# Storing two 2 MB state outputs in 16-row parts between weight loads instead of whole behind the last load

**Profile.** How to read it: one execution, slowest core, us unless ns; L and a number is a source line. 1 busy time by engine, 2 the same in 40 slices (tenths; PEclk the granted TensorE clock), 3 DMA queues, 4 the chain that set the end, 5 groups by cost and what they waited for, 6 DMA issues and landing times.

```text
span 1000.4 us, 13628 instructions; the slowest of 8 cores (997.3 to 1000.4 us)
## 1 busy us (share of the span) xinstructions
PE 845.2 (84%) x5638; PEld 445.2 (45%) x5638; DVE 294.0 (29%) x593; ACT 241.7 (24%) x378; POOL 285.2 (29%) x440
## 2 busy tenths in 40 slices
PE   7899999999999999999989765766677667759674
PEld 5667666666666666666653211221122122212111
DVE  3651545454544154545444130000000000000012
ACT  3233444344424253445331011000000000000000
POOL 1326252625352425252502011222222222300001
PEclk8999999999999999999999988899988999888798
DMA  8999999999999999999999999999999999999998
GB/s 269 333 342 332 330 341 341 334 336 331 343 334 334 344 335 338 338 338 340 330 323 343 335 338 351 337 344 343 340 343 332 340 347 337 344 343 341 338 339 307
DMA packets 35389, 335.84 MB, mean 336 GB/s; under 512 B 4032, under 2 KB 5120, under 8 KB 6400
## 3 DMA queue, kind: packets, MB, share of 16 engines
q1 hardware_dynamic: 35040, 333.92, 98.2%
q10 hardware_dynamic: 288, 1.06, 0.4%
HBM read 329.90 MB, written 5.06 MB: 335 GB/s over the span
## 4 chain that ended last, share of the span: by engine, by line
PE 59%; DMA 36%; DVE 3%; SPq 1%; issue 1%; ACT 0%; DVEq 0%; ACTq 0%
PE acc L742 30%; DMA w_more<-in_weights 26%; DMA w_raw<-in_weights 10%; PE grp L753 8%; PE grp L754 7%; PE grp L755 7%; PE turned L774 2%; PE ssd L861 1%; PE ssd L831 1%; PE ssd L851 1%; DVE x L1144 1%; PE ssd L798 0%; SPq L646 0%; DVE w_low L1058 0%; DVE dt_steps L1088 0%
## 5 line engine op out<-in xcount | busy, mean ns | idle before, releaser
L753 PE MATMUL grp<-x_pack,w_high 128*128 128x258 f32 x640 | 186.3, 291 | 0.0
L754 PE MATMUL grp<-x_pack,w_high 128*128 128x258 f32 x640 | 182.4, 285 | 0.0
L755 PE MATMUL grp<-x_pack,w_low 128*128 128x258 f32 x640 | 180.5, 282 | 0.0
L1387 POOL TENSOR_TENSOR w_low<-w_raw,w_high 128x384 fp32r<-128x384 f32 x81 | 108.8, 1351 | 232.4 <-ACT w_high L909 232.4
L742 PE MATMUL acc<-w_raw,x 128*36 128x512 f32 (+1 forms) x480 | 120.8, 651 | 50.7 <-DMA w_raw<-in_weights 46.5
L742 PE MATMUL acc<-w_raw,x_back 128*50 128x512 f32 x704 | 163.2, 598 | 0.0
L753 PEld LDWEIGHTS grp<-x_pack,w_high 128*128 128x128 f32 x640 | 120.8, 189 | 27.6 <-issue 24.6
L755 PEld LDWEIGHTS grp<-x_pack,w_low 128*128 128x128 f32 x640 | 122.6, 192 | 0.0
L754 PEld LDWEIGHTS grp<-x_pack,w_high 128*128 128x128 f32 x640 | 121.7, 190 | 0.0
L909 ACT ACTIVATE w_high<-w_raw 128x1024 fp32r<-128x1024 f32 x81 | 85.4, 1066 | 134.6 <-PE grp L755 86.8
L1058 DVE TENSOR_TENSOR w_low<-w_raw,w_high 128x640 fp32r<-128x640 f32 x81 | 75.1, 937 | 92.9 <-ACT w_high L909 92.1
(11 more groups left out here) (215 smaller groups left out, 787.2 us busy)
## 6 DMA issues: line engine op xcount, KB each, us to landing
w_raw<-in_weights SPq DMA_DIRECT2D x190, 1024.0 KB, 13.4
w_raw<-in_weights SPq DMA_DIRECT2D x15, 4096.0 KB, 28.3
w_more<-in_weights SPq DMA_DIRECT2D x10, 4096.0 KB, 27.9
w_raw<-in_weights SPq DMA_DIRECT2D x3, 2816.0 KB, 27.4
w_raw<-in_weights SPq DMA_DIRECT2D x3, 2048.0 KB, 22.3
w_more<-in_weights SPq DMA_DIRECT2D x2, 2048.0 KB, 24.9
state_s<-in_state SPq DMA_DIRECT2D x1, 2048.0 KB, 17.3
out_ssm_p<-state_p SPq DMA_DIRECT2D x1, 2048.0 KB, 32.7
```

The source lines that it names most:

```text
L753: pe.matmul(out, whi[:, SPLITS[s] % HIGHS, c], x_pack[:, k, 0, :], start=first, stop=False)
L754: pe.matmul(out, whi[:, SPLITS[s] % HIGHS, c], x_pack[:, k, 1, :], start=False, stop=False)
L755: ins = pe.matmul(out, wlo[:, place_of(s), c], x_pack[:, k, 0, :], start=False, stop=last)
L1387: pool.tensor_tensor(wlo[:, place_of(s), part], raw[:, place_of(s), part], whi[:, SPLITS[s] % HIGHS, part].bitcast(F32), ALU.subtract).the ...
```

**Timings so far.**

- median of 3 runs: 998.54 us (997.22 to 1060.13)
- span of the profiled execution, slowest core: 1000.4 us (cores 997.3 to 1000.4)
- PE, DVE, ACT, POOL busy: 84%, 29%, 24%, 29%
- 16 DMA engines busy with the queue of SyncE: 98.2% of the span
- moved by that queue: 333.92 MB; HBM written 5.06 MB
- loads of `up`, 4 MB each: issue to landing: 28 us

**Reference program.**

```python
def layer(x, s_ssm, s_conv, s_pool, s_ffn, start_pos, lw):
    ...
    proj = x @ w_in
    z, xbc, dt_raw, pool_in, gate_raw = jnp.split(proj, IN_SPLITS, axis=-1)
    ...
    y, new_ssm = ssd_scan(xs, dt, a, bm, cm, s_ssm)
    ...
    y_a = y @ w_br
    y_b, new_pool = pool_mix(pool_in, s_pool, start_pos, w_pool, pool_scale)
    ...
    mix = (g_a * y_a + g_b * y_b) @ w_out
    x1 = layer_norm(ALPHA * x + mix, ln1_g, ln1_b)
    h, new_ffn = causal_dwconv(x1 @ w_up, s_ffn, fconv_w, fconv_b)
    hg, hv = jnp.split(h, 2, axis=-1)
    x2 = layer_norm(ALPHA * x1 + (jax.nn.silu(hg) * hv) @ w_down, ln2_g, ln2_b)
    return x2, new_ssm.astype(x.dtype), new_conv, new_pool, new_ffn
```

**Modification.** Each of the two stores is cut into 8 parts of 16 partitions (256 KB). The 16 parts are issued in turn, one behind each of 16 consecutive loads, from the load of the third slab of `up` on, so that weight loads still to come stand behind them in the same queue. The last wait counts the 16 parts instead of the two stores. What is stored, its bytes and the length of a row stay the same.

```diff
--- before.py
+++ after.py
@@ -242,6 +242,7 @@
 
 
 FFN_ROWS_BEHIND = LOAD_OF[LAST["slab", SLAB_OF["out", 0]]] + 3
+STATES_BEHIND = LOAD_OF[LAST["slab", SLAB_OF["up", 2]]]
 
 
 ROWS, _row = [], 0
@@ -667,10 +668,15 @@
                 if n == FFN_ROWS_BEHIND:
                     sp.wait_ge(branch_added, 4 * len(BATCHES))
                     sp.dma_start(ffn_in, A["ffn_rows"]).then_inc(ffn_loaded, 16)
-            sp.wait_ge(st_read, G)
-            sp.dma_start(O["ssm_p"], ssm_out).then_inc(stored, 16)
-            sp.wait_ge(ty_ready, G)
-            sp.dma_start(O["ssm_s"], state).then_inc(stored, 16)
+                if STATES_BEHIND <= n < STATES_BEHIND + 16:
+                    first, which = divmod(n - STATES_BEHIND, 2)
+                    rows = slice(16 * first, 16 * first + 16)
+                    if which == 0:
+                        sp.wait_ge(st_read, G)
+                        sp.dma_start(O["ssm_p"][rows], ssm_out[rows]).then_inc(stored, 16)
+                    else:
+                        sp.wait_ge(ty_ready, G)
+                        sp.dma_start(O["ssm_s"][rows], state[rows]).then_inc(stored, 16)
             sp.wait_ge(rows_saved, len(SPLIT_SLABS))
             sp.wait_ge(c_conv, 2)
             sp.dma_start(O["conv_p"], conv_p).then_inc(stored, 16)
@@ -684,7 +690,7 @@
             sp.wait_ge(ln_dve, 4)
             sp.wait_ge(ln_pool, 2)
             sp.dma_start(O["y"], res).then_inc(stored, 16)
-            sp.wait_ge(stored, 7 * 16)
+            sp.wait_ge(stored, (5 + 16) * 16)
             for signal in rows_stored:
                 sp.wait_ge(signal, 16)
 
```

**Forecast.** The prediction took the weight stream to bound the kernel, DMA engines busy 0.99 at 338 GB/s in the middle of up. It summed 998.5 + 12.4 - 1 + 2 to about 1012 us, range 1005 to 1026.

**Outcome.** The kernel now needs 1.6% more time.

| | before | with the change |
|---|---|---|
| median | 997.89 us | 1013.82 us |
| range of the undisturbed runs | 997.22 to 998.54 | 1011.89 to 1016.15 |
| ratio, 95% interval | | 1.0165, 1.0147 to 1.0183 |
| span of the profiled execution | 1000.4 us | 1009.9 us |

The kernel became 15.9 us slower. So sizes are taken from the timed runs and from the profiles of one chip.

A forecast was written before the change was run, and what follows sets the result against it.

The forecast's parts named there:

- The stores cost next to nothing where they were: Tail before the change: stores issued at 959.3 us land at about 992.0 and 993.4 on idle DMA; y does not wait.
- The parts push every later load back, to the end: Weight loads from up on: 16 parts of 0.78 us each delay later loads, the last by 12.4 us; tail stays 13 us.
- 12.4 us, the bytes at the rate of the loads: Weight stream: 16 parts of 0.262 MB at 338 GB/s, 0.78 us each, delay the last load by 12.4 us.
- 2 us for the narrow rows: Parts in the stream: 16 rows touch few partitions, may run below a whole store's rate; 2 us added.
- About 1 us comes back at the end of the loads: Last weight loads: they no longer share the engines with the state stores, worth about 1 us less.
- The way to no slowdown: Weight stream: writes run beside the HBM reads and the parts hide in them, leaving about 1000 us.
- the 402 GB/s of the tail: Between 980 and 990 us, stores mixed in: a stored byte may be cheaper than a loaded one, 4.19 MB in 10.4 us.

**Why the prediction held in size, and where its steps did not.**

**The main cause.** The change took 4.19 MB of stores out of a tail in which they were free and put them in front of weight loads, on DMA engines that are busy for 1.00 of the stretch. It made the kernel 15.9 us slower (ratio 1.0165, 1.0147 to 1.0183; measured again later, 998.5 to 1014.3 us). In profiles of one chip the 17 loads among which the 16 parts stand took 16.7 us longer with the change, 225.1 against 208.4 us, and the mean span of the cores rose by the same 16.7 us (993.4 to 1010.1), so the rest of the kernel took as long as before. (The first profile of each kernel gives 13.4 us for these loads, as in that profile of before every load had slower packets.) With the same bytes stored whole and early, in two transfers, the kernel rose by 17.3 us.

**"The stores cost next to nothing where they were": right.** With both state stores left out the kernel took 997.9 us against 998.1 (ratio 0.9997, 0.9987 to 1.0008). This bounds what they cost to 1.3 us. They landed while the last matmuls and the layer norm ran, and y did not wait for them.

**"The parts push every later load back, to the end": right.** y is issued 9.4 us after the last matmuls begin, 9.8 before, so the end itself did not change, it started later. When only one of the two outputs was moved, the kernel, on another chip, rose by 9.8 us (8.3 to 11.4), a little over half.

**"12.4 us, the bytes at the rate of the loads": the term that was mis-sized.** For reads it is right: two whole loads of 2 MB put at the place of the stores cost 11.5 us (ratio 1.0115, 1.0097 to 1.0133; 12.5 us in the stretch of those 17 loads), and the rate stayed at 346 to 347 GB/s on every core. Stores cost 16.7 us in that stretch. Their own packets took only 9.8 us per engine, 613 ns for 16 KB, which is less than a load needs for these bytes. But the packets of the weight loads, 32 KB each, grew from 1512 to 1561 ns in the mean, and over 2192 packets on 16 engines that is 6.8 us. 9.8 and 6.8 make 16.6 of the 16.7. The slower load packets are those beside the parts, 1557 to 1576 ns in the 16 loads that have one ahead; in the load before them the same run has 1515 and in the last four 1502 to 1511. In the busy times by stretch this shows as 339 to 341 GB/s instead of 346 to 348 at a DMA share of 1.00. Whoever times a store by its own packets misses 40% of its price. Stored whole and early, the packets of the stores were themselves slower (14.4 us) and the loads of the stretch less so (210.0 us instead of 207.0), four of them with packets of 1555 to 1635 ns and the others about as before: the price is about the same and falls on other packets. What in the path makes reads and writes hold each other up, the memory or the engines, no run shows.

**"2 us for the narrow rows": the right direction for a wrong reason.** In the stream the 16 partitions do not make a store dearer: 16 rows of 16 KB on 16 partitions gave 1.0165 and 1.0160, whole stores of 128 rows 1.0174 (1.0151 to 1.0198), and parts of 2 KB rows on all 128 partitions 1.0202 (1.0178 to 1.0225), which is more and not less; why the short rows cost more is open. Narrow rows do cost in two other places. With loads of 16 rows at the same places the kernel rose by 18.7 us, with whole loads by 11.5. That was on another chip, but the 16 KB packets took 963 against 734 ns, and the weight loads beyond the stretch differ by 2% only (1543 against 1510 ns). And the same 16 narrow stores behind the last load made the kernel 9.3 us slower: there the engines moved 230 GB/s at a share of 0.97 (406 with whole stores), 15 issues of small stores ahead of y held the queue for 26.4 us, and y was issued at 1002.9 us though it was ready at 991.9. The Trainium skill, page "SBUF — State Buffer", section "Door 1: The DMA port swizzle (why `[64,N]` ≈ `[32,N]`)", says that the rate of a DMA depends on how many of 16 ports its partitions reach, and that partitions 0 to 15 reach four. The tail agrees in direction (230 against 406 GB/s); in the stream the median packet of a narrow store took 611 ns, as in the kernel with whole stores at the end, so there the measurement does not show it.

**"About 1 us comes back at the end of the loads": not settled.** Without any state stores the kernel took 0.2 us less, with an interval from 1.3 us less to 0.8 us more. That holds zero, and 1 us as well.

**The sum.** 12.4 - 1 + 2 gave 13.4 us and 1012 us; measured were 15.9 us (16.4 by the ratio) and 1013.8. The place of the loss was seen, the price of a stored byte in a stream of reads was set too low, and the addition for narrow rows covered part of that by chance. **The way to no slowdown**, stores that hide beside the reads, fell: the 402 GB/s of the tail were read as a sign that stores are cheap, but that was a stretch in which the loads were running out, and in the full stream the rate fell to 340 GB/s with stores mixed in.

**What to carry to other kernels.**

Traffic that nobody waits for belongs behind the last transfer that somebody waits for; moving it ahead on a DMA that was full cost about its bytes at the stream's rate for wide reads, and more for stores and for narrow reads. In this stream of reads a stored byte cost about a third more than a loaded one (4.19 MB: 16.7 us as stores, 12.5 us as wide reads), and with stores in parts the surplus was on the neighbours' packets, so compare the length of the whole stretch, or the neighbours' packets beside the transfer and away from it, and not the transfer's own time. At the tail keep the stores wide and few: the same bytes in narrow parts held the queue that the last output needs.

**What the runs showed of the hardware that was not expected.**

- Writes slow the reads around them, by 3.2% per packet over the stretch (1512 to 1561 ns) for 6% more bytes; wide reads of the same size do not (1514 ns). The effect is local: two whole stores lengthened the packets of four 4 MB loads (1555 to 1635 ns), and those of the loads behind were about as before.
- A 16 KB packet of a store on 16 partitions took 613 ns in the mean, one of a wide load 734, one of a load on 16 partitions 963 (on another chip).
- Chips can differ by more than half of the effect: the kernel before took 998.1 and 998.5 us on two of them and 1009.3 us on a third.
